# Group copies moved to ScalarE, fillers cut, first expert's weights fetched without the block list, in a two-layer hybrid encoder

### What does this kernel compute?

```python
for l in range(DEPTH):
    h = rms_norm(x, norm_g[l, 0]) * (1.0 + sc_a) + sh_a
    y = token_mix(h, ...)        # h @ w_in -> GLA, sliding-window attention, HGRN2; sigmoid gates; w_out
    x = x + g_a * rms_norm(y, norm_g[l, 1])
    h = rms_norm(x, norm_g[l, 2]) * (1.0 + sc_f) + sh_f
    y = swiglu(h, ...) if l % 2 == 0 else moe_swiglu(h, ...)
    x = x + g_f * rms_norm(y, norm_g[l, 3])

def moe_swiglu(h, w_router, w_gate, w_up, w_down):     # top 2 of 8, blocks of 128 rows of one expert
    top_logit, top_e = lax.top_k(xs @ w_router, TOP_K)
    top_w = jax.nn.softmax(top_logit, axis=-1)
    ...
    y = (jax.nn.silu(xb @ w_gate[e]) * (xb @ w_up[e])) @ w_down[e]
```

### Which lines change?

The kernel is changed in five places: who copies the groups, how many fillers there are, where the first decay of the scan stands, in which order ScalarE does splits and gate copies, and the start of the expert stage (loads of expert 0, the buffer of the router's tables, the order of the router's work on VectorE).

```diff
-        logit_rows = work[0:N_EXP, 1152:1152 + SEQ]
-        rt = work[:, 0:1024].rearrange("p (i n) -> p i n", n=16)
+        logit_rows = p_sum[0:N_EXP, :]
+        rt = log_f[:, 512:768].rearrange("p (i n) -> p i n", n=16)
 def load_moe(sp, u, src):
-            sp.wait_ge(s_merged if u.slot < MRING - 1 else s_items, 8 if u.slot < MRING - 1 else 1)
+            sp.wait_ge(s_merged, 8)
-        BUSY = {0: 23, 4: 11, 12: 11, 14: 8, 15: 8}
+        BUSY = {0: 12, 4: 4, 12: 11, 14: 8, 15: 8}
 @block.sync
             for c, (w, k0) in enumerate(((wg, 0), (wg, 4), (wu, 0), (wu, 4))):
                 moe_up(sp, 0, w, 0, 0, k0, c)
+            for j in range(MOE_STEPS - 1):
+                moe_step(0, 0, j, None)
             sp.wait_ge(s_ids, 1)
+            second = sp.value_load(ids[0:1, 2:3], min_val=0, max_val=N_EXP - 1)
+            moe_step(0, 0, MOE_STEPS - 1, second)
             before = sp.value_load(ids[0:1, 0:1], min_val=0, max_val=MAX_OVER) + (N_EXP - 1)
-            with sp.Fori(0, before) as it:
+            with sp.Fori(1, before) as it:
 @block.scalar
+                def take_group(i, block):
+                    act.wait_ge(s_tr, g_layer + 4 + i + 1)
+                    copy(ft[:, block * SEQ:block * SEQ + 512], group_bank(g_layer + 4 + i)).then_inc(s_free, 1)
+                    if c == 3:      # take_group(0), (1);  c == 4: (2) to (5);  c == 5: glr_t and (7);  c == 6: (8), (9)
...
                 for i in range(4):
+                    sp_.upto(base + 2 * N_WIN + i + 3, end)
                     act.wait_ge(s_st, 4 * l + i + 1)
...
                     nc.scalar.activation(k_buf[:, 0:nb * P], banks(6, 2)[:, 0:nb * P], ACT.Copy).then_inc(s_pt, 1)
+                    if i == 3:
+                        decay(0)
                     merge_done(i)
-                    sp_.upto(base + 2 * N_WIN + i + 3, end)
...
-                decay(0)
                 for i in range(NA):
...
                     if i < 7:
+                        sp_.upto(base + 2 * N_WIN + 4 + i + 3, end)
                         merge_done(4 + i)
-                        sp_.upto(base + 2 * N_WIN + 4 + i + 3, end)
 @block.vector
-                def take_group(i, block):
-                    dve.wait_ge(s_tr, gw + i + 1)
-                    v.tensor_copy(ft[:, block * SEQ:block * SEQ + 512], group_bank(gw + i)).then_inc(s_free, 1)
...             # its calls at c == 3, 4, 5, 6 are gone from VectorE too
-            gathered_half(0)
-            gathered_half(1)
-            ...  # wsel, pos_items, w_items, cur: now after s_ids
             ch.link(v.memset(rt[:, 11:16, :], 0.0))
             ...  # rank, shifts
+            gathered_half(0)
             ...  # idf, hots, prods
             v.tensor_copy(ids[:], idf[0:1, :]).then_inc(s_ids, 1)
+            gathered_half(1)
+            ...  # wsel, pos_items, w_items, cur
+            split_moe_lo(dve, MoeUnit(3, 0))
             ...  # tables of the extra blocks
-            v.memset(cur[:, 6:8], 0.0).then_inc(s_items, 1)
-            split_moe_lo(dve, MoeUnit(3, 0))
             mult(FFN_STEPS, U_MOE + 4)
 @block.tensor
                         pe.wait_ge(s_eva, 30 * l + 6)
-                        busy_hi(50 if l else 28)
                         stage_groups(gw + 4, stage_g)
...
                     if i < 3:
                         swa_scores(i + 1)
                     else:
-                        busy(2, 4)
+                        args(0)
                     swa_out(i)
...
-                args(0)
                 for i in range(NA):
...
                 branch(0)
-                busy(6, 8)
+                busy(6, 12)
                 branch(1)
                 branch_product(0)
-                busy(6, 7)
+                busy(6, 11)
...
             for c in range(4):
                 if c < 2:
                     pe.wait_ge(s_hglo, c + 1)
-                else:
-                    busy(3, 0 if c < 3 else 10)
                 moe_product(0, c, c // 2, 4 * (c % 2))
+            busy(3, 4)
             pe.wait_ge(s_ids, 1)
```

More of the change, by code:

```diff
@@ L293, in program @@
         s_ids = sem("item_experts_ready")
-        s_items = sem("item_tables_filled")
         s_selw = sem("item_sel_ready")
@@ L586, in _, with moe_step @@
             wg, wu, wd = [a[n].rearrange("o e k n -> (o e) k n") for n in ("moe_w_gate", "moe_w_up", "moe_w_down")]
+            def moe_step(d, e, j, following):
+                last = j == MOE_STEPS - 1
+                if not last or following is not None:
+                    to, of = (following, 0) if last else (e, j + 1)
+                    for c, (w, k0) in enumerate(((wg, 0), (wg, 4), (wu, 0), (wu, 4))):
+                        moe_up(sp, d + j, w, to, of, k0, 4 + c)
+                at = 4 if last and following is None else 8
+                for half in range(2):
+                    moe_down(sp, d + j, wd, e, j, half, at + half)
             def moe_item(d, e, following):
                 for j in range(MOE_STEPS):
[L590 to L597, removed]
+                    moe_step(d, e, j, following)
             sp.wait_ge(s_lo, U_MOE)
@@ L871, in _ @@
                             nc.scalar.activation(bias[:], bias_raw, ACT.Copy).then_inc(s_bhi, 1)
+                    if c == 3:
+                        take_group(0, 10)
+                        take_group(1, 12)
                     if c == 4:
+                        if l == 0:
+                            act.wait_ge(s_bias, 2)
+                        take_group(2, 14)
+                        take_group(3, 16)
+                        take_group(4, 6)
+                        take_group(5, 8)
                         act.wait_ge(s_eva, 30 * l + 8)
@@ L879, in _ @@
                     if c == 5:
+                        act.wait_ge(s_tr, g_layer + 4 + 7)
+                        copy(glr_t[0:16, :], group_bank(g_layer + 4 + 6)[0:16, 0:SEQ]).then_inc(s_free, 1)
+                        take_group(7, 4)
                         act.wait_ge(s_logf, l + 1)
@@ L885, in _ @@
                     if c == 6:
+                        act.wait_ge(s_macc, products_before(FFN_MOD if l == 0 else len(MOD)))
+                        take_group(8, 0)
+                        take_group(9, 2)
                         g = g_layer + 4 + 10
@@ L924, in merge_done @@
                         nc.scalar.activation(merge_gate(m, t), ps[:, t, :], ACT.Sigmoid).then_inc(s_eva, 1)
[L926 to L933, removed]
-                    sp_.upto(base + 2 * N_WIN + i + 3, end)
-                    if i < 3:
-                        swa_exp(i + 1)
                 def decay(i):
@@ L943, in decay @@
                     nc.scalar.activation(e_buf, banks(4, 2), ACT.Exp).then_inc(s_exp, 1)
+                swa_exp(0)
+                for i in range(4):
+                    sp_.upto(base + 2 * N_WIN + i + 3, end)
+                    act.wait_ge(s_st, 4 * l + i + 1)
+                    if i > 0:
+                        act.wait_ge(s_so, 4 * l + i)
+                    nb = 4 * (i % 2 + 1)
+                    nc.scalar.activation(k_buf[:, 0:nb * P], banks(6, 2)[:, 0:nb * P], ACT.Copy).then_inc(s_pt, 1)
+                    if i == 3:
+                        decay(0)
+                    merge_done(i)
+                    if i < 3:
+                        swa_exp(i + 1)
                 def out_taken(r):
@@ L1380, in _ @@
                     if c == 3:
-                        take_group(0, 10)
-                        take_group(1, 12)
                         if l == 0:
@@ L1401, in _ @@
                             v.tensor_tensor(log_f, log_f, v_h, ALU.subtract).then_inc(s_logf, 1)
[L1402 to L1408, removed]
                     if c == 5:
-                        dve.wait_ge(s_tr, gw + 7)
-                        v.tensor_copy(glr_t[0:16, :], group_bank(gw + 6)[0:16, 0:SEQ]).then_inc(s_free, 1)
-                        take_group(7, 4)
                         log_part_lo(1, 1)
                     if c == 6:
-                        dve.wait_ge(s_macc, products_before(FFN_MOD if l == 0 else len(MOD)))
-                        take_group(8, 0)
-                        take_group(9, 2)
                         dve.wait_ge(s_tr, gw + 11)
@@ L1618, in _ @@
             idf = rt[:, 13:15, :].rearrange("p i n -> p (i n)")[:, 0:1 + SPARE]
-            hots = work[:, 1024:1024 + 8 * MAX_OVER].rearrange("p (r e) -> p r e", e=N_EXP)
-            prods = work[:, 1088:1088 + 8 * MAX_OVER].rearrange("p (r e) -> p r e", e=N_EXP)
+            hots = log_f[:, 768:768 + 8 * MAX_OVER].rearrange("p (r e) -> p r e", e=N_EXP)
+            prods = log_f[:, 832:832 + 8 * MAX_OVER].rearrange("p (r e) -> p r e", e=N_EXP)
             def bc(col):
@@ L1682, in gathered_half @@
                 v.tensor_tensor(x_lo[:, w], hg_tmp[:, w], x_hi[:, w].bitcast(F32), ALU.subtract).then_inc(s_hglo, 1)
-            gathered_half(0)
-            gathered_half(1)
-            ch.link(v.tensor_tensor(one1, one1, bc(small[:, 8:10]), ALU.mult))
```

(33 more changed lines are left out.)

### What did one profiled run look like?

The page is one execution under the profiler, slowest core; times in us unless marked ns, Lnnn a source line. Parts: engine busy times, 40 slices in busy tenths (PEclk is TensorE's granted clock), DMA queues, the critical chain, the costliest instruction groups (busy, mean ns, idle before and its releaser), DMA issues.

```text
span 2052.3 us, 25752 instructions
## 1 busy us (share of the span) xinstructions
PE 1958.0 (95%) x9254; PEld 1566.7 (76%) x9278; DVE 1635.7 (80%) x1448; ACT 1164.5 (57%) x1026; POOL 108.5 (5%) x133
## 2 busy tenths in 40 slices
PE   4999998999999999998989999999999999999997
PEld 2777786778876677776668888888888888888886
DVE  5964588777777845788778998989989898998987
ACT  2635344343337245344456776767677676776775
POOL 0100011001111100120000000000000000000000
PEclk9999899999999899999999999999999999999999
DMA  9863131658865643223369999999999999999994
GB/s 333 281 215 124 62 103 61 225 189 293 298 240 182 228 144 105 81 83 103 124 234 368 355 366 346 354 361 348 371 335 362 348 363 355 347 368 345 364 363 158
DMA packets 237034, 527.48 MB, mean 257 GB/s; under 512 B 13039, under 2 KB 37784, under 8 KB 236969
## 3 DMA queue, kind: packets, MB, share of 16 engines
q1 hardware_dynamic: 224328, 480.69, 65.9%
q0 software_dynamic: 12640, 45.91, 6.4%
HBM read 524.47 MB, written 2.10 MB: 257 GB/s over the span
## 4 chain that ended last, share of the span: by engine, by line
PE 76%; DVE 13%; ACT 4%; issue 4%; DMA 2%; SPq 0%; DVEq 0%; ACTq 0%
PE ps L2294 29%; PE ps L425 20%; PE ps L2309 13%; PE ps L1902 3%; PE ps L2137 2%; DVE mem L1133 2%; DVE w_lo L395 2%; DVE w_lo L362 1%; ACT w_hi L391 1%; PE ps L2263 1%; PE ps L2317 1%; DVE mem L1488 1%; ACT w_hi L358 1%; PE ps L2280 1%; PE ps L1853 1%
## 5 line engine op out<-in xcount | busy, mean ns | idle before, releaser
L362 DVE TENSOR_TENSOR w_lo<-ring,w_hi 128x2048 fp32r<-128x2048 f32 x168 | 384.6, 2290 | 67.8 <-ACT w_hi L358 67.0
L358 ACT ACTIVATE w_hi<-ring 128x2048 fp32r<-128x2048 f32 x168 | 322.3, 1919 | 179.6 <-PE ps L2294 128.2
L362 DVE TENSOR_TENSOR w_lo<-mem,w_hi 128x2048 fp32r<-128x2048 f32 x168 | 383.3, 2289 | 37.3 <-ACT w_hi L358 35.4
L358 ACT ACTIVATE w_hi<-mem 128x2048 fp32r<-128x2048 f32 x168 | 321.7, 1919 | 103.4 <-PE ps L2294 56.2
L2294 PE MATMUL ps<-w_hi,x_hi 128*128 128x512 f32 x896 | 357.6, 399 | 6.9 <-DVE w_lo L362 5.0
L395 DVE TENSOR_TENSOR w_lo<-ring,w_hi 128x2048 fp32r<-128x2048 f32 (+1 forms) x113 | 253.8, 2252 | 124.4 <-ACT w_hi L391 124.2
L2294 PE MATMUL ps<-w_hi,x_lo 128*128 128x512 f32 x896 | 350.6, 391 | 0.0
L2294 PE MATMUL ps<-w_lo,x_hi 128*128 128x512 f32 x896 | 349.8, 390 | 0.0
L425 PE MATMUL ps<-w_hi,x_hi 128*128 128x512 f32 (+1 forms) x816 | 327.8, 402 | 7.2 <-DVE x_lo L1193 5.4
L425 PE MATMUL ps<-w_hi,x_lo 128*128 128x512 f32 (+1 forms) x816 | 318.8, 391 | 0.0
L425 PE MATMUL ps<-w_lo,x_hi 128*128 128x512 f32 (+1 forms) x816 | 318.8, 391 | 0.0
(11 more groups left out here) (310 smaller groups left out, 2221.5 us busy)
## 6 DMA issues: line engine op xcount, KB each, us to landing
ring<-in_moe_w_up_dram SPq DMA_DIRECT2D x111, 1024.0 KB, 6.9
mem<-in_moe_w_gate_dram SPq DMA_DIRECT2D x110, 1024.0 KB, 6.4
mem<-in_moe_w_down_dram SPq DMA_DIRECT2D x57, 1024.0 KB, 5.8
ring<-in_moe_w_down_dram SPq DMA_DIRECT2D x55, 1024.0 KB, 6.2
mem<-in_w_mod_dram POOLq DMA_DIRECT2D x80, 512.0 KB, 5.6
ring<-in_w_in_dram SPq DMA_DIRECT2D x68, 512.0 KB, 4.7
ring<-in_w_merge_dram SPq DMA_DIRECT2D x48, 512.0 KB, 4.3
ring<-in_w_branch_dram SPq DMA_DIRECT2D x24, 512.0 KB, 4.6
```

The lines of the kernel that those rows point to most:

```text
L358: nc.scalar.activation(w_hi[:, u.half, :], moe_ring[u.slot], ACT.Copy).then_inc(s_hi, 1)
L362: nc.vector.tensor_tensor(w_lo[:, u.half, :], moe_ring[u.slot], w_hi[:, u.half, :].bitcast(F32), ALU.subtract).then_inc(s_lo, 1)
```

### What were the times without the change?

| what | value |
| --- | --- |
| median of 3 runs | 2050.81 us (2044.61 to 2051.28) |
| profiled execution: its own time | 2054.01 us |
| profiled execution: span of the trace | 2052.3 us |
| mean granted TensorE clock | 0.986 |
| PE busy | 1958.0 us, 95% |
| DVE busy | 1635.7 us, 80% |
| ACT busy | 1164.5 us, 57% |
| chain that ended last | PE 76%, DVE 13%, ACT 4%, issue 4%, DMA 2% |

### What did the forecast say?

TensorE was taken to set the end almost everywhere, with savings only before the gapless expert loop. Terms 14 + 7 + 7 + 6 = 34 us, less 3 us given back, made 2020 us, range 2003 to 2036 us.

### What happened to the run time?

Run time went down by 2.4%.

The changed kernel takes 2000.36 us (median of 4 runs, 1997.31 to 2002.69), against 2051.05 us before (4 runs). The ratio is 0.9755, with a 95% interval of 0.9727 to 0.9784: 50.7 us less. The forecast of 2020 us had the direction; its range, 2003 to 2036 us, ends 2.6 us above the measured time.

The account below looks back on a forecast made before the run.

Parts of the forecast that it names:

- Input projections: Both layers' input projections: with group copies on ScalarE, TensorE's filler-covered waits for VectorE go; 14 us in layer 1, 7 us in layer 0.
- the low part of the weights: Layer 1's input projection: the second unit's, made at 692.1, would then end last, in time for a product begun near 690.
- The scan: Start of the scan: the first decay, put first, comes about 3.5 us earlier in both layers, 7 us.
- The expert stage: Start of the expert stage: fetching the load beforehand gives 4.5 us, and part of 2.7 us from the clock; 6 us taken.
- Giving back 3 us to ScalarE's new load: ScalarE gets the group copies and later gate copies, so some waits reappear: 3 us off the gain.
- The way to a slower kernel: Without fillers TensorE pauses more and the clock falls; 200 more matmuls slowed, 46 us, near 2062 us; chance of slower 0.03.

### Why the size was wrong and the direction right

The main cause of the 50.7 us is that TensorE's list no longer waits on two other engines' in-order lists. The largest part is the input projections. With the ten copies alone put back on VectorE the kernel took 2026.3 us, 25.9 us more, and TensorE waited 8.38 us and 15.91 us at the two group turns, bare. The second part is the order of the scan: with that alone as before it took 2022.4 us, 22.1 us more. The start of the expert stage gave 7.0 us by the traces. These three sum to 55 us, more than the 50.7 us measured. By the start of the same matmuls in the traces of both kernels the three parts are 23.1, 22.7 and 7.0 us. The low stretches of the clock sit elsewhere in each kernel, which may be the difference; no run isolates it.

**Input projections, forecast 14 us in layer 1 and 7 us in layer 0: right in kind, layer 0 too low.** The reading was that fillers covered a wait for VectorE, so that copies on ScalarE free both. The traces show 9.6 us up to layer 0's attention and 13.5 us in layer 1's stretch. What was forecast to end last, the low part of the weights, did not: in layer 1 TensorE waited 2.14 us for VectorE to finish a row of modulation values, and for no weights. The two halves of the edit are not worth the same. With only the copies back on VectorE, and the fillers away, these two stretches took 22.8 us longer than in the changed kernel, so cutting fillers alone gives next to nothing. With only the fillers put back the kernel took 2012.0 us and the two stretches 6.2 us longer, so by this estimate moving the copies alone gives about 17 of the 23.1 us. The other 5 us or so of that run's loss came elsewhere, at low stretches of the clock in layer 1's attention and scan.

**The scan, forecast 3.5 us in each layer, 7 us in all, for the earlier first decay: this is the step that failed.** The order of the scan is worth 22.1 us by the run, 22.7 us by the traces (13.5 and 9.2). Of these, by the same matmuls, 8.8 us are the earlier first products of the scan (4.4 us in each layer, which is what the term was about), 7.5 us the clock behind them, 3.1 us the fillers cut at the fifth round, and 3.4 us waits of later rounds. The term had the wrong cause for the first and put the other three at nothing.

First, the term counted the move of the decay and not that of the splits. In the kernel before, a weight split of 1.91 us stood on ScalarE ahead of the decay, between two table loads:

```profile
211.03 1.28 ACT L924 ACT_TABLE_LOAD   x1
212.33 1.09 ACT L924 ACTIVATE mem<-ps 128x512 f32<-128x512 f32 x2
213.30 1.91 ACT L391 ACTIVATE w_hi<-ring 128x2048 fp32r<-128x2048 f32 x1
215.23 1.28 ACT L943 ACT_TABLE_LOAD   x1
```

With late decay and the old fillers, but the splits still early, the kernel took 2007.2 us, and TensorE did not wait for the decay at all; putting the splits back too cost 15.3 us more, with 1.75 us of wait behind the fillers in each layer, waits of 0.57 and 0.75 us in later rounds, and a fall of the clock. Moving the split was enough to hide the decay behind the fillers. With these fillers the early decay itself gave nothing: with the decay early the kernel took 2010.2 us. What it gives under the short fillers was not run.

Second, the fillers were taken as cover, while some of them were the work itself. In the kernel before, the timeline of TensorE at the fifth round of layer 0's scan shows the scores right behind the fillers, with no idle time in brackets:

```profile
250.97 2.32 PE L1815 MATMUL ps<-tb 128*128 128x512 bf16 x10
253.22 1.82 PE L2137 MATMUL ps<-mem 64*128 64x128 f32 x14
```

Where nothing stands in brackets behind a filler stretch, it may have run past its data. Here at least 7 of the 11 fillers were too many, 1.5 us: with 4 the scores still follow at once. This row was there to be read before. Put back together with the fillers of the first round, they cost 6.2 us in the two layers by the same matmuls, and the kernel took 2010.2 us.

Third, the clock. The kernel before ran its first scan rounds in layer 0 at a granted clock of 0.51 over 11 us, after TensorE had waited 1.75 us behind 23 fillers; the changed kernel ran them at 1.00. At the lower of the two levels (1.2 and not 2.4 GHz) matmuls of 512 columns started 0.43 us apart, not 0.23 us. This is worth about 6 us in layer 0 and 1.6 us in layer 1. The low stretch was in the page before; I charged nothing for it and took nothing back. Over the whole kernel the mean clock rose from 0.986 to 0.991. As an estimate, (1 - 0.986) x 2052 = 28.7 us of full-speed time were lost before and (1 - 0.991) x 2001 = 18.0 us after; both are upper bounds, for part of the low stretches fell in idle time. The Trainium skill, page "TensorE: Matmul & The Clock Gate", section "Terms", prices time at a reduced clock as that time × (1 − K/N), with K/N the share of clock pulses let through; at half rate that is half of it, and the trace is close to this, with 0.43 us against 0.23 us between starts.

**The expert stage, forecast 6 us: measured 7.0 us, by a mechanism that was half wrong.** From the first expert product to the loop's first took 18.65 us before and 14.17 us after, 4.5 us as forecast, and the twelve matmuls after it ran at full clock, 3.02 us against 5.49 us, which gave 2.5 us where I had counted on a part. But I put the 4.5 us down to weights "fetched beforehand". With the fetch made to wait for the block list again the kernel took 2000.3 us, no more. VectorE writes the list 1.0 us after the first product starts now, and wrote it 6.4 us after it before, so that even a late load lands before VectorE is free to split it. What gained is then in the other edits of this stage, of which the router's new order on VectorE is the likeliest; none of them was run alone.

**Giving back 3 us to ScalarE's new load: did not happen.** ScalarE's busy time is 1173.2 us against 1164.5 us, and the copies cost TensorE 0.48 us of wait in each layer.

**The way to a slower kernel, pauses that bring the clock down: real, but not here.** With the copies back on VectorE and no fillers TensorE paused 8.38 and 15.91 us, the turns after each pause took 1.94 us and not 1.03 us, and the mean clock was 0.985. In the changed kernel the pauses went with the fillers. The 2062 us named for this case do not add up: 46 us on top of 2020 us are 2066 us.

The sum was then 31 us where 50.7 us were measured: 15.7 us of the miss by the traces are the scan, 3 us the giving back, and 2.6 us layer 0's projection. Another 1.0 us came at the expert stage. Against these stand 1.1 us lost before the first projection, 0.5 us missing in layer 1's projection, and 1.0 us by which the traces differ more than the medians.

### What carries over to other kernels?

Filler matmuls can be read from the trace: idle time in brackets behind them says how much wait is left, none says they may already be too long, and when the cause of a wait is taken away its fillers must go with it. When an in-order engine makes something late, look at everything that stands ahead of it in its list: here a weight split of 1.9 us mattered more than where the late operation itself stood. And a headline part of an edit may be the one that does nothing, as the early fetch here: one line of the kernel undid it, and the time stayed at 2000.3 us.

### What did the runs show of the hardware?

A pause of TensorE much shorter than the low stretch it precedes can come before a fall of the granted clock: 1.75 us idle after 5.1 us of dense bf16 fillers, then 11 us at 0.51 to 0.52, in two different kernels and two different layers. In the other layer of both kernels the same pause had no such fall right behind it. In the run with late decay and no such pause the clock stayed at 1.00 in both layers; in the run with the projections' fillers it fell behind 0.75 us of idle time in layer 1 and not in layer 0 with the same 0.75 us. The pause alone therefore does not decide it, and what else does is open.

A change of function on ScalarE, as from sigmoid to exp, shows as a table load of 1.28 us in every kernel here; the Trainium skill, page "ScalarE activation tables: per-element evaluation and per-set limits", section "What a function is on this engine", gives 1283 ns for the load between two functions in different sets, and the trace agrees. The old order had two of them between the attention's copy and the first decay, the new one has none.
